# A transformer layer with product-key experts: one copy and six modulation steps reordered in the heads, and five weight and input arrays laid out in the order of their loads

### What does this kernel compute?

```python
sh1, sc1, g1, sh2, sc2, g2 = split(silu(c) @ w_ada + b_ada, 6)          # w_ada: 2048 x 12288
csh1, csc1, ...            = split(silu(c_ctx) @ w_ada + b_ada, 6)
h, hc = x * (1 + sc1) + sh1, ctx * (1 + csc1) + csh1
proj  = h @ w_in                                                          # per head: dq dk dv mq mk mv mo, and gates
w     = softmax(q1 @ k1.T * s) - lam * softmax(q2 @ k2.T * s)             # differential attention, 8 heads
d_lat = head_rms_norm(w @ v)                                              # in blocks of 128 queries
m_lat = bidirectional mLSTM of silu(conv(mq, mk)), mv, gates, sigmoid(mo) # 8 heads
x     = layer_norm(ALPHA * x + g1 * (concat(d_lat, m_lat) @ w_out))       # w_out: 2048 x 2048
xs    = x * (1 + sc2) + sh2
eidx, gates = top 16 of 128 x 128 product keys, for each of 8 heads       # 128 experts a token
act   = gelu(einsum('td,ted->te', xs, peer_u[eidx])) * gates              # peer_u, peer_v: 16384 x 2048
x     = layer_norm(ALPHA * x + g2 * einsum('te,ted->td', act, peer_v[eidx]))
```

### Which lines change?

In the heads, ScalarE's copy of the third block's transposed weights (`keep_wt(h, 2)`) moves ahead of the fourth block's exponentials (`exps(h, 3)`); the copy of `mo` and the SiLU of `k` follow those. VectorE's modulation steps 10 to 12 move from before the fourth block's maximum to behind `keep_att(h, 2)`, where steps 13 to 15 follow them.

The arrays for the modulation weights, the inputs, the gate weights, the output weights and the value table are stored in DRAM so that each load reads one contiguous run for each partition. The sizes, slots, order and number of the loads stay, but for the inputs, whose latent and context parts are now loaded together. A value unit is 128 runs of 4 KB instead of 256 of 2 KB, a first modulation unit 128 of 8 KB instead of 512 of 2 KB, a later piece 128 of 4 KB instead of 256 of 2 KB, an output unit 128 of 4 KB instead of 256 of 2 KB, the gate weights 128 of 2 KB instead of 2048 of 128 bytes. `peer_v` also stays in its old layout, for the gathers.

```diff
         def out_unit(sp, c, u):
-            sp.dma_start(oR[:, u % 4, :, :], ov[:, u * OUK:(u + 1) * OUK, c, :]).then_inc(s_o[u % 4], 16)
+            sp.dma_start(oR[:, u % 4, :, :].rearrange("p k c -> p (k c)"),
+                         wout[bass.ds(OUNITS * c + u, 1), :, :].rearrange("a p f -> p (a f)")).then_inc(s_o[u % 4], 16)
...
                     def unit(n):
-                        c, kq = n // 4, n % 4
                         if n >= 4:
                             sp.wait_ge(s_unit, n - 3)
-                        sp.dma_start(wr[:, kq, :, :], wv4[:, QK * kq:QK * kq + QK, c // 2 + 4 * (c % 2), :]).then_inc(s_aw[kq], 16)
+                        sp.dma_start(wr[:, n % 4, :, :].rearrange("p k c -> p (k c)"), wmod[n]).then_inc(s_aw[n % 4], 16)
 
                     def inputs(q):
                         ks = slice(QK * q, QK * q + QK)
-                        sp.dma_start(hT[:, ks, 0:SEQ], xv[:, ks, :]).then_inc(s_x[q % 2], 16)
-                        sp.dma_start(hT[:, ks, SEQ:T], cxv[:, ks, :]).then_inc(s_x[q % 2], 16)
+                        sp.dma_start(hT[:, ks, :].rearrange("p k t -> p (k t)"), xin[q]).then_inc(s_x[q % 2], 16)
...
-                    sp.dma_start(wg[:], wgate.rearrange("(k p) g -> p k g", p=P)).then_inc(s_x[0], 16)
+                    sp.dma_start(wg[:].rearrange("p k g -> p (k g)"), wgate).then_inc(s_x[0], 16)
...
                         sp.wait_ge(s_aused, PIECES * h + 2 * d + 2)
-                        sp.dma_start(AW[:, 2 * (d % ADA_SLOTS):2 * (d % ADA_SLOTS) + 2, :],
-                                     wv4[:, 2 * d % KT:2 * d % KT + 2, SH_CHUNKS + 2 * h + 2 * d // KT, :]).then_inc(s_aw[d % ADA_SLOTS], 16)
+                        sp.dma_start(AW[:, 2 * (d % ADA_SLOTS):2 * (d % ADA_SLOTS) + 2, :].rearrange("p k c -> p (k c)"),
+                                     wada[bass.ds(PIECES // 2 * h + d, 1), :, :].rearrange("a p f -> p (a f)")).then_inc(s_aw[d % ADA_SLOTS], 16)
...
                         exps(h, 2)
                         keep_wt(h, 1)
+                        keep_wt(h, 2)
                         exps(h, 3)
-                        if proj: keep_mo(g)
-                        keep_wt(h, 2)
-                        if proj: silu_k(g)
+                        if proj:
+                            keep_mo(g); silu_k(g)
                         keep_wt(h, 3)
...
-                        weights(h, 2); keep_att(h, 1); ada(h, 1, 10, 13); maxima(h, 3)
+                        weights(h, 2); keep_att(h, 1); maxima(h, 3)
                         if proj: conv_kc(g)
-                        weights(h, 3); ada(h, 1, 13, 14); keep_att(h, 2); ada(h, 1, 14, KT)
+                        weights(h, 3); keep_att(h, 2); ada(h, 1, 10, KT)
                         keep_att(h, 3)
...
         def v_unit(sp, m, u):
 
-            vd = peer_v.rearrange("(n b p) d -> p n b d", b=GROUP, p=P)
-            sp.dma_start(VR[:, u % 4, :, :], vd[:, bass.ds(2 * m + u % 2, 1), :, chunk[u // 2]].rearrange("p a b d -> p (a b) d")).then_inc(s_vb[u % 4], 16)
+            unit = peer_vt[bass.ds(8 * m + 4 * (u % 2) + u // 2, 1), :, :]
+            sp.dma_start(VR[:, u % 4, :, :].rearrange("p b d -> p (b d)"), unit.rearrange("a p f -> p (a f)")).then_inc(s_vb[u % 4], 16)
```

More of the change, by code:

```diff
@@ L81, with program @@
 assert (LT - DT) * NEXP == NS * SUPER and NEXP == NS * XROWS * XSLOTS
-def program(nc, xT, x, cxT, ccol, wada, bcol, bcolr, wseq, wgate, gbias, convw, convb, lamv, gcol,
-            wout, lnv, wq, keysT, peer_u, peer_v, peer_ut, consts, rope, out):
+def program(nc, xin, x, ccol, wmod, wada, bcol, bcolr, wseq, wgate, gbias, convw, convb, lamv, gcol,
+            wout, lnv, wq, keysT, peer_u, peer_v, peer_ut, peer_vt, consts, rope, out):
     f32, f32r, u32 = mybir.dt.float32, mybir.dt.float32r, mybir.dt.uint32
@@ L172, in program @@
         ring = over("ring", "hH", [P, 2, KT, CHUNK])
-        ov = wout.rearrange("(k p) (n c) -> p k n c", p=P, c=CHUNK)
         oR = over("oR", "hH", [P, 4, OUK, CHUNK])
         def out_unit(sp, c, u):
-            sp.dma_start(oR[:, u % 4, :, :], ov[:, u * OUK:(u + 1) * OUK, c, :]).then_inc(s_o[u % 4], 16)
+            sp.dma_start(oR[:, u % 4, :, :].rearrange("p k c -> p (k c)"),
+                         wout[bass.ds(OUNITS * c + u, 1), :, :].rearrange("a p f -> p (a f)")).then_inc(s_o[u % 4], 16)
         def mix_rows(sp, i, k0, k1):
@@ L274, in _ @@
                     sp.dma_start(cst[:], consts[:, 0:2 * P]).then_inc(s_small, 16)
-                    wv4 = wada.rearrange("(k p) (n c) -> p k n c", p=P, c=CHUNK)
-                    xv, cxv = xT.rearrange("(k p) t -> p k t", p=P), cxT.rearrange("(k p) t -> p k t", p=P)
                     def unit(n):
-                        c, kq = n // 4, n % 4
                         if n >= 4:
                             sp.wait_ge(s_unit, n - 3)
-                        sp.dma_start(wr[:, kq, :, :], wv4[:, QK * kq:QK * kq + QK, c // 2 + 4 * (c % 2), :]).then_inc(s_aw[kq], 16)
+                        sp.dma_start(wr[:, n % 4, :, :].rearrange("p k c -> p (k c)"), wmod[n]).then_inc(s_aw[n % 4], 16)
                     def inputs(q):
                         ks = slice(QK * q, QK * q + QK)
-                        sp.dma_start(hT[:, ks, 0:SEQ], xv[:, ks, :]).then_inc(s_x[q % 2], 16)
-                        sp.dma_start(hT[:, ks, SEQ:T], cxv[:, ks, :]).then_inc(s_x[q % 2], 16)
+                        sp.dma_start(hT[:, ks, :].rearrange("p k t -> p (k t)"), xin[q]).then_inc(s_x[q % 2], 16)
                     def first_weights(i):
@@ L1015, in _ @@
                         dve.drain().then_inc(s_aused, 1)
-                    dve.wait_ge(s_x[0], 16 * 7)
+                    dve.wait_ge(s_x[0], 16 * 6)
                     dve.tensor_tensor(lamp[:], lam4[:, 0:4:2, :], lam4[:, 1:4:2, :], ALU.mult)
@@ L1033, in _ @@
                         dve.drain()
-                        dve.wait_ge(s_x[q % 2], 32 * (q // 2) + (32 if q % 2 else 16 * 7))
+                        dve.wait_ge(s_x[q % 2], 16 * (q // 2) + (16 if q % 2 else 16 * 6))
                         for k in range(QK * q, QK * q + QK):
@@ L2119 @@
     w = w_in[:, :NPROJ * H * HD].reshape(4, QK, P, NPROJ, H, HD)[:, :, :, [3, 4, 5, 6, 0, 1, 2]]
+    wa = np.asarray(w_ada)[0].reshape(4, QK, P, 6 * D // CHUNK, CHUNK)
     consts, rope = constants()
     arrays = {
-        "xT": con(np.asarray(x)[0].T), "x": con(np.asarray(x)[0]), "cxT": con(np.asarray(ctx)[0].T),
+        "xin": con(np.concatenate([np.asarray(x)[0].T, np.asarray(ctx)[0].T], 1).reshape(4, QK, P, T).transpose(0, 2, 1, 3).reshape(4, P, QK * T)),
+        "x": con(np.asarray(x)[0]),
         "ccol": con(np.concatenate([np.asarray(c)[0].reshape(KT, P).T, np.asarray(c_ctx).reshape(KT, P).T], 1)),
-        "wada": con(np.asarray(w_ada)[0]), "bcol": con(b_ada[:2 * D].reshape(2 * KT, P).T), "bcolr": con(b_ada[2 * D:].reshape(4 * KT, P).T),
+        "wmod": con(wa[:, :, :, :SH_CHUNKS].reshape(4, QK, P, 2, 4, CHUNK).transpose(4, 3, 0, 2, 1, 5).reshape(UNITS, P, QK * CHUNK)),
+        "wada": con(wa[:, :, :, SH_CHUNKS:].reshape(8, 2, P, 16, CHUNK).transpose(3, 0, 2, 1, 4).reshape(8 * 16, P, 2 * CHUNK)),
+        "bcol": con(b_ada[:2 * D].reshape(2 * KT, P).T), "bcolr": con(b_ada[2 * D:].reshape(4 * KT, P).T),
         "wseq": con(w.transpose(4, 3, 0, 2, 1, 5).reshape(QUARTERS, P, QK, P)),
-        "wgate": con(w_in[:, 7 * H * HD:]), "gbias": gates_of_directions(np.asarray(gate_b)[0]),
+        "wgate": con(w_in[:, 7 * H * HD:].reshape(KT, P, NGATES * H).transpose(1, 0, 2).reshape(P, KT * NGATES * H)), "gbias": gates_of_directions(np.asarray(gate_b)[0]),
         "convw": con(np.asarray(conv_w)[0].reshape(CONV, 2 * H, HD).transpose(2, 1, 0).reshape(P, 2 * H * CONV)),
@@ L2130 @@
         "gcol": con(np.stack([np.asarray(diff_norm_g)[0], np.asarray(mlstm_norm_g)[0]], 1)),
-        "wout": con(np.asarray(w_out)[0]),
+        "wout": con(np.asarray(w_out)[0].reshape(OUNITS, OUK, P, OUT_CHUNKS, CHUNK).transpose(3, 0, 2, 1, 4).reshape(OUT_CHUNKS * OUNITS, P, OUK * CHUNK)),
         "lnv": con(np.stack([np.asarray(a)[0] for a in (ln1_g, ln1_b, ln2_g, ln2_b)])),
@@ L2136 @@
         "peer_ut": con(np.asarray(peer_u)[0].reshape(NEB, P, KT, P).transpose(0, 3, 2, 1)),
+        "peer_vt": con(np.asarray(peer_v)[0].reshape(NEB // GROUP, GROUP, P, OUT_CHUNKS, CHUNK).transpose(0, 3, 2, 1, 4).reshape(NEB // GROUP * OUT_CHUNKS, P, GROUP * CHUNK)),
         "consts": consts, "rope": rope,
```

### Where does the old version spend its time?

The page is one execution under the profiler, slowest core; times in us unless marked ns, Lnnn a source line. Parts: engine busy times, 40 slices in busy tenths (PEclk is TensorE's granted clock), DMA queues, the critical chain, the costliest instruction groups (busy, mean ns, idle before and its releaser), DMA issues.

```text
span 3897.4 us, 59055 instructions
## 1 busy us (share of the span) xinstructions
PE 3546.3 (91%) x20968; PEld 3128.5 (80%) x20968; DVE 2908.0 (75%) x3762; ACT 1175.3 (30%) x1890; POOL 1160.8 (30%) x986
## 2 busy tenths in 40 slices
PE   7999999999997896994879999999999999999886
PEld 3687787778776683443779999999999999999885
DVE  1555565664665312799879999999999999999987
ACT  1222212322222222113933333333333333333331
POOL 1343444444441544002022222222222222222231
PEclk8999999999998897997989999999999999999998
DMA  9443333333334432112689999999999999999995
GB/s 362 152 128 112 108 119 116 110 116 116 114 111 152 166 111 90 65 65 71 207 310 373 374 366 369 367 371 374 369 367 374 374 368 377 370 362 374 352 350 222
DMA packets 300858, 950.05 MB, mean 244 GB/s; under 512 B 24386, under 2 KB 67842, under 8 KB 230018
## 3 DMA queue, kind: packets, MB, share of 16 engines
q1 hardware_dynamic: 243202, 542.47, 40.1%
q0 software_dynamic: 55296, 402.68, 26.4%
q10 hardware_dynamic: 2304, 4.20, 0.3%
HBM read 914.55 MB, written 33.60 MB: 243 GB/s over the span
## 4 chain that ended last, share of the span: by engine, by line
DVE 16%; DVEq 15%; PE 6%; issue 6%; ACT 4%; DMA 3%; ACTq 0%; SPq 0%; POOLq 0%
DVEq L1987 14%; DVE Ub L1985 6%; ACT UH L1209 3%; DVE acc_r L1993 2%; DVE UL L1213 2%; DMA VR<-peer_v 2%; DVE VL L1949 2%; DVE acc_x L1993 1%; PE PS L1834 1%; PE PS L1835 1%; PE PS L1836 1%; DVE GB L1955 1%; ACT AHa L1896 1%; PE PS L1227 0%; PE PS L1228 0%
## 5 line engine op out<-in xcount | busy, mean ns | idle before, releaser
L1227 PE MATMUL PS<-xh,UH 128*128 128x320 f32 x2048 | 633.3, 309 | 17.6 <-POOL UL L1213 17.6
L1835 PE MATMUL PS<-AL,VH 128*128 128x320 f32 x2048 | 641.4, 313 | 0.0
L1228 PE MATMUL PS<-xl,UH 128*128 128x320 f32 x2048 | 633.6, 309 | 0.0
L1229 PE MATMUL PS<-xh,UL 128*128 128x320 f32 x2048 | 633.4, 309 | 0.0
L375 PE MATMUL PS<-hH,WH 128*128 128x512 f32 (+1 forms) x1312 | 484.0, 369 | 8.3 <-ACT kk L690 7.4
L1787 POOL DMA_INDIRECT Vb<-peer_v,stage x192 | 242.8, 1264 | 772.8 <-DVE acc_r L1993 513.1
L376 PE MATMUL PS<-hL,WH 128*128 128x512 f32 (+1 forms) x1312 | 464.0, 354 | 0.0
L377 PE MATMUL PS<-hH,WL 128*128 128x512 f32 (+1 forms) x1312 | 463.1, 353 | 0.0
L1834 PE MATMUL PS<-AHa,VH 128*128 128x320 f32 x1024 | 325.6, 318 | 110.3 <-DVE AL L1959 81.7
L1227 PEld LDWEIGHTS PS<-xh,UH 128*128 128x128 f32 x2048 | 385.2, 188 | 17.8 <-issue 17.8
L1787 POOL DMA_INDIRECT Ub<-peer_u,stage x192 | 225.3, 1174 | 583.4 <-DVE Ub L1985 535.7
(11 more groups left out here) (331 smaller groups left out, 7284.8 us busy)
## 6 DMA issues: line engine op xcount, KB each, us to landing
UR<-peer_ut SPq DMA_DIRECT2D x128, 1024.0 KB, 7.0
VR<-peer_v SPq DMA_DIRECT2D x256, 512.0 KB, 8.0
AW<-wada SPq DMA_DIRECT2D x128, 512.0 KB, 3.8
WR<-wseq SPq DMA_DIRECT2D x224, 256.0 KB, 2.6
wr<-wada SPq DMA_DIRECT2D x32, 1024.0 KB, 11.3
gates_dram<-GS SPq DMA_DIRECT2D x10, 2048.0 KB, 8.9
GB<-gates_dram SPq DMA_DIRECT2D x32, 640.0 KB, 6.4
oR<-wout SPq DMA_DIRECT2D x32, 512.0 KB, 3.8
```

Source lines behind the costliest of these rows:

```text
L1227: pe.matmul(dst, UH[:, j % 2, k, :], xh[:, k, :], start=(k == 0), stop=False)
L1228: pe.matmul(dst, UH[:, j % 2, k, :], xl[:, k, :], start=False, stop=False)
L1229: last = pe.matmul(dst, UL[:, j % 2, k, :], xh[:, k, :], start=False, stop=(k == KT - 1))
L1835: pe.matmul(low, VH[:, slot, j, cols], AL[:, :, b, :], start=False, stop=False)
```

### How long did it take before?

| what | value |
|---|---|
| time, median of 3 runs | 3903.03 us (3894.15 to 3905.36) |
| profiled execution, its own time | 3899.16 us |
| its span | 3897.4 us |
| TensorE busy (PE) | 3546.3 us, 91% |
| VectorE busy (DVE) | 2908.0 us, 75% |
| ScalarE busy (ACT) | 1175.3 us, 30% |
| mean DMA rate | 244 GB/s; 300858 packets, 950.05 MB |
| granted TensorE clock, mean | 0.959 |
| `VR<-peer_v` loads | x256, 512 KB each, 8.0 us to landing |
| `UR<-peer_ut` loads | x128, 1024 KB each, 7.0 us to landing |
| `wr<-wada` loads | x32, 1024 KB each, 11.3 us to landing |
| `oR<-wout` loads | x32, 512 KB each, 3.8 us to landing |

### Faster or slower?

Run time went down by 1.4%.

The changed kernel takes 3848.04 us (median of 4, 3842.98 to 3849.85), the kernel before 3900.55 us beside it (median of 4, 3894.15 to 3905.36): a ratio of 0.9861, 95% interval 0.9848 to 0.9874. The span of the profiled execution fell from 3897.4 to 3846.3 us, by 51.1 us.

What follows compares the result with a forecast made beforehand. TensorE was taken to pace the heads, except for one hole in each, and the output projection, and DMA to bind the start; 43 + 6 + 7 + 1 = 57 us, 3903 - 57 = 3846 us, range 3822 to 3872.

Steps and rivals of the forecast that it cites:

- The step that failed: Heads: TensorE idles 6.12 us because ScalarE's copy queues behind the fourth block's exponentials; moving steps also brings that maximum sooner.
- The size in the heads: Seven heads, waits summing to 42.9 us: 5.5 to 6 us back in each, modulation steps ending just before TensorE asks.
- The last head: Last head: the moves of the copy and modulation steps give 2 to 4 us back.
- The start: First 97 us, bound by DMA at 362 GB/s: 35 MB at about 382 GB/s take 5 to 6 us less.
- The bound: Start: DMA binds the first 97 us, at a DMA share of 1.02 and 362 GB/s.
- The output projection: Output projection: paced by TensorE, so the layouts give about 1 us.
- The expert stage: Last stage: larger value packets gain nothing in steady turns; its last 300 us may give 5 to 8 us.
- The feared opposite: Expert turns: doubled value packets delay row gathers, each of 32 turns grows 2.5 us: 3926 us; chance of slower 0.03.
- the sum of 57 us: Whole kernel: 43 us from heads, 6 from start, 7 from last stage's end, 1 from output projection.

### Why was the prediction right on the time, and where its account was wrong?

The prediction said 3846 us (3822 to 3872), faster; the changed kernel takes 3848.04 us against 3900.55, a ratio of 0.9861 (0.9848 to 0.9874).

**The main cause.** About two thirds of the gain comes from one idle hole of TensorE in each head, which VectorE's modulation steps had kept open. Before, TensorE waited 6.1 us in each of seven heads for ScalarE's copy of the third block's transposed weights (42.9 us in all), and ran its next matmuls mostly at the lower clock (0.64 granted in the mean of 6.8 us). The profiles put 37.3 of the 51.1 us gained into the seven heads (978.2 us to 940.9); the last head lost 2.4 of them. What closed the hole is the new place of VectorE's six modulation steps: with that move alone the kernel took 3867.14 us against 3903.22 (ratio 0.99, 0.9881 to 0.9919) and seven heads 940.1 us. With the copy's move alone it took 3887.79 us (ratio 0.9965), and with the steps and the layouts but the copy in its old place 3846.86 us, the same as the whole change. The rest is mainly the layouts: alone they gave 3883.43 us (ratio 0.9952, 0.9936 to 0.9969).

**The step that failed: what held the copy.** The prediction read the hole as the copy's place in ScalarE's queue, and gave the steps the lesser part, that the fourth maximum comes sooner. It is the other way round. The copy stood behind the exponentials, and these waited 12.46 us for a maximum that VectorE reached only after three modulation steps of 3.4 us. The copy's move alone lets the value products start, but TensorE then waits 4.7 us before the fourth block's transposes, since VectorE takes the third block's result out of PSUM only after the same steps, the maximum and the weights; this gained 14 to 15 us. The steps' move alone gained 36 to 39 us, and the copy's move on top of it nothing that can be measured. The steps stood ahead of both waits, the copy only of one. The combined effect came out near because both moves were reckoned together; how it was divided between them was wrong.

**The size in the heads: 38.5 to 42 us in seven heads expected, 37.3 measured.** Two terms that the prediction lacked are of opposite sign. A hole costs more than its idle time: the matmuls of one head are busy 135.35 us with the 6.1 us hole and 132.93 us with a hole of 1.7 us and the granted clock at 1.00. And the steps, which were expected to end just before TensorE asks for them, come late in their new place: TensorE waits 1.0 to 1.8 us a head for them, 8.3 us in seven, with a short stretch at the lower clock behind it.

**The last head: 2 to 4 us gained expected, 2.4 us lost** (46.5 to 48.9 us). The last head has no projections to fill TensorE's waits, so the six steps, 5 us in a row, stand in the open; TensorE waits for them 3.92 us where it had waited 0.90 for ScalarE, here in its timeline of the changed kernel:

```profile
1234.59 1.83 PE L474 MATMUL PS<-ones,acc 128*128 128x1 f32 x8 [3.92 <-DVE acc L964]
```

Without the copy's move the last head took 51.0 us, so there the copy's move was of use. Together the heads gave 34.9 us, not 43.

**The start: 5 to 6 us expected, 9.7 measured** (8.1 with the layouts alone). The bound was right and the loads gave nearly what was expected of them: ScalarE's copy of the last modulation sums, which waits for these loads, came at 116.5 us (116.8 with the layouts alone) instead of 123.0, 6.2 to 6.5 us sooner. The prediction took 382 GB/s as the new rate, and priced 97 us. Measured were 387 GB/s over the first 97 us, and the stretch in which loads bind lasts longer: between 90 and 110 us the rate was 383 GB/s before and 420 after. The other 3 us are TensorE's clock behind the loads: over the 80 us that follow, the granted clock was 0.94 before, 0.96 with the layouts alone and 0.98 in the changed kernel, and each such step is 1.6 us. A kernel with the start as before had 0.96 there too, so the first of the two steps can come without the layouts. Whether the second comes from them no run here shows.

The Trainium skill ("DMA: Bandwidth & Descriptors", section "Where 436 GB/s comes from") puts the HBM limit of a core at about 358 GB/s, half of a stack that two cores share, and says that this side binds for transfers between HBM and SBUF; beside it stands a measurement of 425 GB/s. As a bound for this kernel, which runs on one core, the first figure doesn't hold: by it the start, at 362 GB/s, could not have got shorter, and the trace shows 387 over 97 us and 420 over 20 us, which agrees with the second.

**The output projection: 1 us expected, none measured.** The loads of its weights land in 3.3 us instead of 3.8, and the stretch that holds it takes 680.0 us instead of 679.7. TensorE paces it: in both kernels it is busy through all of 145 us there (1300 to 1445 us before, 1254 to 1399 after).

**The expert stage: 5 to 8 us expected at its end, 6.7 in the profiles, 11 to 12 by times with the value layout alone** (3892.05 against 3903.22 us). That steady turns gain nothing is right for the usual turn, 58.2 us with either layout. What the prediction missed is that some turns aren't usual: with runs of 2 KB, in the profiles of three kernels, 3 to 5 turns of an execution took 59 to 62 us, with value loads of 11 to 14 us in the chain of waits; with runs of 4 KB there were none in four profiles. At the stage's end, where the prediction looked for its 5 to 8 us, little was gained: from the start of the last three turns to the end of the kernel it took 291.1 us before and 289.4 after. How often a long turn happens differs between executions with the same loads, 1846 to 1854 us for the stage, so one pair of profiles was a poor measure of it. The four stages with runs of 4 KB took 1840.5 to 1841.7 us.

**The feared opposite, that longer value runs hold back the row gathers, did not come.** In the changed kernel the gathers of `peer_u` and `peer_v` land in 8.2 and 8.4 us (8.4 both before), and VectorE stays at 563 of 600 us busy. With the value layout alone they land in 8.5 and 8.7 us, and the kernel is faster all the same.

So the sum of 57 us, against 51 in the profiles, was near the mark partly by luck, since misses cancelled: 8 us too much in the heads, 4 too little at the start (3 of them the clock), and for the value table a size of 7 us that came nearly all from other turns than the expected ones.

Open: why value loads of 2 KB runs are at times 11 to 14 us long. The runs tie them to the run length; whether the cost of each run or the order in which the 16 engines serve the gathers beside them makes them long, no run here separates. Nor was one of the six modulation steps moved without the others, so how the gain divides among them isn't shown.

### What carries over to other kernels?

When an engine waits for an entry that sits deep in another engine's queue, follow the queue back to what that entry's predecessors wait for, and ask what else waits there: here filler work ahead of a maximum held two chains, and moving the filler (36 to 39 us alone) was worth more than moving the copy (14 to 15 us alone). Moves that both shorten one wait don't add, so try each alone before crediting either. Filler put in one lump at the end is free only where the waiting engine has other work; the first or last turn of a loop, which lacks it, has to be costed by itself.

### What did the runs show of the hardware?

- A hole of 6.1 us in TensorE's work was followed by a mean granted clock of 0.64 over the next 6.8 us and 2.4 us of extra matmul time in the head. The length of the wait alone doesn't tell: in the changed kernel waits of 1.0 to 1.8 us were followed by a stretch at the lower clock in each of seven heads (in the fourth, 0.66 over 3.5 us behind a wait of 1.02 us), while with the copy in its old place a head with a wait of 1.9 us kept 1.00, and one with a wait of 3.2 us too. Why, no run here shows.
- The first 97 us moved 362 GB/s with modulation weights and inputs in runs of 2 KB or less, and 387 GB/s with the weights in runs of 8 KB and the inputs in runs of 12 KB; between 90 and 110 us it was 383 and 420 GB/s. Value units of 512 KB landed in 8.0 us in runs of 2 KB and in 6.7 us (7.4 with that layout alone) in runs of 4 KB.
